# Three Silus ahead of a stage's first rounding, and the last transposed set sent in two parts

## What was changed

On ACT, `hi_h(0)` moves from ahead of the loop to behind the three Silus of step 1. In step 7 the set of small transfers is split: tile 0 is moved as soon as its own transpose is done, then comes the load of chunk 15, then tiles 1 and 2 are moved, and these signal semaphores of their own (`last_in`). So there are 16 transfers of 16 KB and 16 of 32 KB where there were 16 of 48 KB. ACT and DVE now take the rounding and split of at + 6 first, then tile 0 of the hidden values, then at + 7, then tiles 1 and 2.

```diff
-                    def move(c):
+                    def move(c, first, last, signal):
                         at = ALL * ffn_no[b] + NT * c
-                        sp.wait_ge(rows_turned, at + NT)
+                        sp.wait_ge(rows_turned, at + last)
...
-                                sp.dma_start(moved[32 * q:32 * q + 32, :, r * P:(r + 1) * P],
-                                             turned[32 * r:32 * r + 32, :, q * P:(q + 1) * P]).then_inc(moved_in[q], 16)
+                                sp.dma_start(moved[32 * q:32 * q + 32, first:last, r * P:(r + 1) * P],
+                                             turned[32 * r:32 * r + 32, first:last, q * P:(q + 1) * P]).then_inc(signal[q], 16)
...
                             load_down(2 * c)
-                            move(c)
+                            move(c, 0, 1, moved_in)
                             load_down(2 * c + 1)
+                            move(c, 1, NT, last_in)
...
-                    def hi_h(c):
+                    def hi_h(c, first=0, last=NT):
                         for q in range(4):
-                            act.wait_ge(moved_in[q], 64 * (FC * f + c + 1))
+                            if (c, last) == (FC - 1, NT):
+                                act.wait_ge(last_in[q], 64 * (f + 1))
+                            else:
+                                act.wait_ge(moved_in[q], 64 * (FC * f + c + 1))
...
-                    hi_h(0)
                     for c in range(1, FC):
                         at = n0 + gate_chunk(c)
                         for t in range(NT):
                             silu(c, t)
+                        if c == 1:
+                            hi_h(0)
                         round_chunk(at + 4)
                         round_chunk(at + 5)
+                        round_chunk(at + 6)
                         if c < FC - 1:
-                            round_chunk(at + 6)
                             round_chunk(at + 7)
-                        hi_h(c)
-                        if c < FC - 1:
+                            hi_h(c)
                             round_chunk(at + 8)
                             round_chunk(at + 9)
                         else:
-                            round_chunk(at + 6)
+                            hi_h(c, 0, 1)
                             round_chunk(at + 7)
+                            hi_h(c, 1, NT)
...
@@ DVE, gated_rows
                         dve.wait_ge(moved_in[q], 64 * (at // NT))
+                        if c == 0:
+                            dve.wait_ge(last_in[q], 64 * ffn_no[b])
...
@@ DVE, step 7
                         else:
                             split_chunk(at + 6)
+                            lo_h(c, 0, 1)
                             split_chunk(at + 7)
+                            lo_h(c, 1, NT)
```

More of the change, by code:

```diff
@@ L202, in build_trunk @@
         moved_in = [sem(f"moved_in{q}") for q in range(4)]
+        last_in = [sem(f"last_in{q}") for q in range(4)]
         h_hi = sem("h_hi")
@@ L431, in _ @@
                     load_wide(n0 + gate_chunk(1) + 2, up, BANK)
-                    move(0)
+                    move(0, 0, NT, moved_in)
                     for c in range(1, FC):
@@ L439, in _ @@
                             load_wide(n0 + gate_chunk(c + 1), gate, (c + 1) * BANK)
-                            move(c)
+                            move(c, 0, NT, moved_in)
                             load_wide(n0 + gate_chunk(c + 1) + 2, up, (c + 1) * BANK)
@@ L635, in silu @@
                         act.activation(rows_g[:, t, :], banks[6 + t % 2][:, :], ACT.Silu).then_inc(rows_silu, 1)
-                    def hi_h(c):
+                    def hi_h(c, first=0, last=NT):
                         for q in range(4):
-                            act.wait_ge(moved_in[q], 64 * (FC * f + c + 1))
+                            if (c, last) == (FC - 1, NT):
+                                act.wait_ge(last_in[q], 64 * (f + 1))
+                            else:
+                                act.wait_ge(moved_in[q], 64 * (FC * f + c + 1))
                         if c >= 2:
                             act.wait_ge(down_mm, down0[b] + 2 * c - 2)
-                        for t in range(NT):
+                        for t in range(first, last):
                             act.activation(hhi[:, c % 2 * 4:c % 2 * 4 + 4, tokens(t)].rearrange("p k (r i) -> p k r i", i=32),
@@ L997, in up_product, with lo_h @@
                         gated_rows(b, c, t, banks[7 - t % 2])
-                    def lo_h(c):
-                        for t in range(NT):
+                    def lo_h(c, first=0, last=NT):
+                        for t in range(first, last):
                             dve.wait_ge(h_hi, ALL * f + NT * c + t + 1)
@@ L1020, in _ @@
                             split_chunk(at + 7)
-                        lo_h(c)
-                        if c < FC - 1:
+                            lo_h(c)
                             split_chunk(at + 8)
```

## The program it belongs to

```python
def swiglu_ffn(x, w_gate, w_up, w_down):
    return (jax.nn.silu(x @ w_gate) * (x @ w_up)) @ w_down

h = swiglu_ffn(rms_norm(x, norm_pre[i, 0]), ffn_w_gate[i, 0], ffn_w_up[i, 0], ffn_w_down[i, 0])
x = x + 0.5 * rms_norm(h, norm_post[i, 0])
...
x = x + rms_norm(h, norm_post[i, 1])
h = swiglu_ffn(rms_norm(x, norm_pre[i, 2]), ffn_w_gate[i, 1], ffn_w_up[i, 1], ffn_w_down[i, 1])
x = x + 0.5 * rms_norm(h, norm_post[i, 2])
```

## The kernel as it stood

| | us |
|---|---|
| median of three runs | 2160.76 |
| profiled execution, device time | 2158.13 |
| its span | 2156.0 |
| TensorE busy | 2093.2 (97%) |
| VectorE busy | 965.3 (45%) |
| ScalarE busy | 710.9 (33%) |
| GpSimd busy | 156.6 (7%) |

### One profiled run, no edit

The page is one execution under the profiler, slowest core; times in us unless marked ns, Lnnn a source line. Parts: engine busy times, 40 slices in busy tenths (PEclk is TensorE's granted clock), DMA queues, the critical chain, the costliest instruction groups (busy, mean ns, idle before and its releaser), DMA issues.

```text
span 2156.0 us, 23528 instructions
## 1 busy us (share of the span) xinstructions
PE 2093.2 (97%) x9688; PEld 1749.0 (81%) x9688; DVE 965.3 (45%) x984; ACT 710.9 (33%) x790; POOL 156.6 (7%) x159
## 2 busy tenths in 40 slices
PE   9899999899999999998999999899999999999997
PEld 7788888688778888886788888688999887888885
DVE  6333343536653343435434334365744453433443
ACT  5322322445332322324223233243333342323321
POOL 0000000001200000000000000010544400000000
PEclk9999999999999999999999999999999999999998
DMA  6454443364444444434444444334444434444441
GB/s 201 140 173 150 132 151 132 112 199 137 147 139 161 135 151 152 132 119 147 136 155 137 139 154 151 130 128 163 160 130 131 139 114 143 155 157 132 136 147 64
DMA packets 187584, 307.89 MB, mean 143 GB/s; under 512 B 15396, under 2 KB 87332, under 8 KB 187351
## 3 DMA queue, kind: packets, MB, share of 16 engines
q1 hardware_dynamic: 183462, 292.73, 41.3%
q0 software_dynamic: 4016, 13.67, 2.1%
HBM read 273.31 MB, written 7.86 MB: 130 GB/s over the span
## 4 chain that ended last, share of the span: by engine, by line
PE 91%; SPq 4%; DMA 2%; DVE 1%; issue 1%; ACT 1%; POOL 0%; DVEq 0%; ACTq 0%; POOLq 0%
PE bank L1389 17%; PE bank L1390 17%; PE bank L1391 17%; PE bank L1450 10%; PE bank L1451 9%; PE bank L1452 9%; SPq L424 3%; PE bank L1440 2%; PE bank L1442 2%; PE bank L1441 2%; PE bank L1688 1%; DMA moved_sb<-turned_sb 1%; PE bank L1374 1%; DMA gla_state_sample<-s_sb 1%; ACT hhi_sb L643 0%
## 5 line engine op out<-in xcount | busy, mean ns | idle before, releaser
L815 DVE TENSOR_TENSOR wlo_sb<-raw_sb,whi_sb 128x2048 fp32r<-128x2048 f32 x243 | 550.2, 2276 | 561.1 <-ACT whi_sb L503 561.0
L1389 PE MATMUL bank<-whi_sb,xhi_sb 128*128 128x512 f32 x1704 | 667.3, 392 | 19.6 <-ACT rows_g_sb L635 19.6
L1390 PE MATMUL bank<-wlo_sb,xhi_sb 128*128 128x512 f32 x1704 | 665.6, 391 | 0.0
L1391 PE MATMUL bank<-whi_sb,xlo_sb 128*128 128x512 f32 x1704 | 665.4, 391 | 0.0
L503 ACT ACTIVATE whi_sb<-raw_sb 128x2048 fp32r<-128x2048 f32 x243 | 456.3, 1904 | 496.1 <-PE bank L1391 313.6
L1389 PEld LDWEIGHTS bank<-whi_sb,xhi_sb 128*128 128x128 f32 x1704 | 321.6, 189 | 88.0 <-ACT rows_g_sb L635 21.3
L1391 PEld LDWEIGHTS bank<-whi_sb,xlo_sb 128*128 128x128 f32 x1704 | 321.5, 189 | 67.0
L1390 PEld LDWEIGHTS bank<-wlo_sb,xhi_sb 128*128 128x128 f32 x1704 | 321.6, 189 | 66.5
L1450 PE MATMUL bank<-whi_sb,hhi_sb 128*128 128x512 f32 x768 | 303.4, 395 | 33.8 <-DVE wlo_sb L815 33.8
L1451 PE MATMUL bank<-wlo_sb,hhi_sb 128*128 128x512 f32 x768 | 302.3, 394 | 0.0
L1452 PE MATMUL bank<-whi_sb,hlo_sb 128*128 128x512 f32 x768 | 302.0, 393 | 0.0
(11 more groups left out here) (167 smaller groups left out, 1423.4 us busy)
## 6 DMA issues: line engine op xcount, KB each, us to landing
raw_sb<-ffn_w_up SPq DMA_DIRECT2D x64, 1024.0 KB, 5.5
raw_sb<-ffn_w_down SPq DMA_DIRECT2D x64, 1024.0 KB, 4.9
raw_sb<-ffn_w_gate SPq DMA_DIRECT2D x62, 1024.0 KB, 5.1
moved_sb<-turned_sb SPq DMA_DIRECT2D x512, 48.0 KB, 2.0
raw_sb<-sgu_w_in SPq DMA_DIRECT2D x24, 1024.0 KB, 5.1
raw_sb<-sgu_w_out SPq DMA_DIRECT2D x12, 1024.0 KB, 4.9
raw_sb<-gla_w_in SPq DMA_DIRECT2D x11, 1024.0 KB, 5.3
raw_sb<-gla_w_out SPq DMA_DIRECT2D x4, 1024.0 KB, 5.6
```

The costliest lines, as they stand in the source:

```text
L815: dve.tensor_tensor(wlo[:, n % NSLOT, filled(n)], raw[:, n % NRAW, filled(n)], whi[:, n % NSLOT, filled(n)].bitcast(F32), ALU.subtract).th ...
L1389: pe.matmul(out, xhi[:, k, tokens(t)], w_hi_part, start=k == 0, stop=False)
L1390: pe.matmul(out, xhi[:, k, tokens(t)], w_lo_part, start=False, stop=False)
L1391: mm = pe.matmul(out, xlo[:, k, tokens(t)], w_hi_part, start=False, stop=k == DK - 1)
```

## Forecast, written ahead of the run

TensorE, busy for 97% of the span, was taken as the bound, so only its stops and slow clock could be won. 28.2 + 43.9 - 6.4 = 65.7 us off 2160.8 gave 2095.1 us, range 2086 to 2108.

## Timing with the edit

Change in run time: -3.1%.

| | before | after |
|---|---|---|
| median of the runs (four each) | 2160.61 us | 2092.62 us (2091.75 to 2096.17) |
| ratio | | 0.9688, 95% interval 0.9672 to 0.9705 |
| profiled execution, device time | 2158.13 us | 2092.88 us |
| its span | 2156.0 us | 2090.8 us |
| granted clock, mean | 0.985 | 0.999 |

The account below looks back on a forecast made before the run.

Parts of the forecast that it names:

- Step 1: Gate group of tile 2 in each feed-forward block: rounding behind three Silus removes four TensorE stops, winning 28.2 us.
- The prices of a stop: Each TensorE stop: its bracket, 0.16 us for the modelled end, and 2.0 (step 1) or 2.36 us (tail) of clock.
- The work named as next to be late: Step 1: `hi_h(0)`, down chunk 0 and up tile 0's product come later, each with 3 us of cover or more.
- Tail: At (0,14) in each feed-forward block: splitting the transfer set removes four TensorE stops with their clock, winning 43.9 us.
- the schedule: First block's tail: chunk 14 and tile 0 ready 5.8 us before TensorE reaches (0,14); tile 1 has 3.6 us cover.
- Given back: First transposes after three tails: next block's first load waits behind SP's longer queue, costing 6.4 us (1 to 8).
- (a): First transposes: the new stops of about 2 us also bring the clock down, costing 7.1 us; 2102 us, chance 0.20.
- (b): First transposes: no new stop, as the load lands in 5.0 us and smaller transfers issue at 0.5; 2089 us, chance 0.18.
- (c): Tail keeps its stop or gets one as long, through an unseen wait; only step 1 pays; 2133 us, chance 0.08.
- (d): Tail: smaller transfers issue at the slowest pace seen, 1.877 us, making the kernel slower; 2233 us, chance 0.02.
- (e): Both stop sites: the change does nothing because the named releasers are not the real ones; 2161 us, chance 0.02.

Follow-up runs that it names:

- the kernel without these stops: Changed kernel with the next block's first chunk rounded after the squares of tile 0 and split after that tile is normalised: 2086.1 us.
- the experiment with the whole set: Changed kernel with the last set of transfers whole again, chunk 14 still rounded and split ahead of the hidden values: 2121.3 us.
- the second edit alone: Kernel before with only the split transfer set and its new order, `hi_h(0)` still ahead of the loop: 2121.35 us.

## Afterwards

### Why the prediction was right

**Step 1, 28.2 us.** 28.6 measured for this edit alone. The prices of a stop (the bracket, 0.16 us for the modelled end, 2.0 us for the clock) hold roughly. The clock's price was read at two of the four stops. At the other two, 645.13 and 1789.10, it was 1.75 and 1.61 us by the same count of 24 matmuls, so the four add up to 7.3 us where 8.0 stands in the sum; 27.6 us is what the trace shows for the term. The work named as next to be late was late by as much as worked out and was covered: `hi_h(0)` is done 1.6 us behind the third Silu (1.7 in the forecast), and the down chunks' roundings follow at once.

**Tail, 43.9 us less what is given back.** The edit alone gave 37.9 us where 37.5 stood. The two tail stops whose clock was not read, at 981.77 and 2125.63, cost 2.44 and 2.26 us, and the term stays 43.9 us. Counted from the third transpose, which is 7.2 us earlier now, the schedule held within 1 us in every step that the timeline shows: both inputs of (0,14) ready 5.8 us ahead, as worked out; two sets from 362.81 to 384.57 (21.8 us; 21.6 in the forecast, 370.0 to 391.6), the next load 0.1 us behind them, tile 0's rounding begun 1.6 us after its set's last issue (1.75), at 375.13, and both sets issued at 0.64 to 0.67 us per transfer. That a smaller transfer issues no faster, on which the give-back rests, was an assumption from a load's issue; it is now shown for 16 and 32 KB.

**Given back, 6.4 us.** 5.0 us by the timeline and 5.7 by the kernel without these stops. The term was mis-sized mainly in one piece, the landing of the next block's first load. The prediction took 6.4 us for it, from a pair of loads back to back; in the first block it was issued at 384.62 and its rounding began at 389.94, 5.3 us later. The range of 1.0 to 2.4 us for this stop held, at 1.65 (1.49 + 0.16).

**How much the close total is worth.** By the trace the terms are 27.6 + 43.9 - 5.0 = 66.5 us, where 28.2 + 43.9 - 6.4 = 65.7 was forecast: the step-1 term was 0.6 us too high and the give-back 1.4 us too high. The gain itself read 68.0, 67.0 and 65.25 us in three comparisons (two sets of runs and the two profiled executions), as the kernel before read 2160.6 in one set and 2159.2 and 2158.8 in others. So an agreement closer than 2 or 3 us is in part luck, and the 2.5 us between 2095.1 and 2092.6 cannot be put down to one term.

**The rivals.** (a) fell: behind the change's three stops of 1.4 to 1.6 us the clock is 1.00. It was nearer than that sounds, as in the experiment with the whole set the clock fell behind stops of 1.81 and 1.88 us. (b) was near on the number but not on the mechanism, as the stops are there. (c) fell too, but had its mechanism in reach: with the set left whole, two shorter stops stay in each tail and 29 of its 38 us are missing, though 2121.3 us is not yet the 2133 of this rival. The prediction ranked the split of chunk 14 and tile 0 as both late without asking what either alone was worth; the experiment did. (d) did not occur: the median issue is 0.598 us over 576 transfers, with the slowest at 2.127. (e) is out: the stops went.

### What to carry to other kernels

A stop names the last of the things that were late; before one reorders for it, write down when the next two would be ready, since with the named one alone repaired the tail won 2.3 us of 11. In an in-order list, an instruction whose wait depends on a transfer should stand behind those whose wait depends on the bottleneck engine and which that engine needs back, such as the Silu that frees a bank. Sixteen of the small transfers here held their issuing queue for 10.2 to 11.2 us at 16, 32 and 48 KB alike, so splitting a set is paid for with the time of everything behind it in that queue: look at the next load there, and move its consumers behind the critical chain (here 5.7 us more).

### What was not expected of the hardware

**The clock.** Single stops of 1.4 to 1.8 us left the granted clock at 1.00 in the stretch behind them (the changed kernel, and the second edit alone), while every stop of 3.8 us and more, up to 12.5, was followed by slow matmuls. So a short stop is not free in every place: with the whole set it fell from full speed behind stops of 1.81 and 1.88 us, which came 4.6 us of work behind a longer one. Why is open. The cost hardly grew with the length: 1.5 to 2.9 us behind the stops of 4.5 to 8.8 us, in the kernel before and in the runs with one edit each, and 1.3 to 2.6 us behind those of about 12.

**Landing.** Smaller transfers do not land clearly sooner. The list of DMA issues of the changed kernel has (KB each, median us from issue to landing):

```profile
moved_sb<-turned_sb SPq DMA_DIRECT2D x448, 48.0 KB, 2.0
moved_sb<-turned_sb SPq DMA_DIRECT2D x64, 32.0 KB, 2.3
moved_sb<-turned_sb SPq DMA_DIRECT2D x64, 16.0 KB, 1.8
```
